# Means of the heads' outputs: squares split for two rounded products, two steps later, in a gated recurrent decoder layer

## What was changed

The three plain fp32 matmuls of a head become six rounded ones, and they move from behind half 2 to behind half 4 of pair 1. For this:

- ScalarE copies the squares into a rounded tile sq_hi right behind the square, waiting for it. It is one instruction of 128x1032 per head.
- VectorE subtracts sq - sq_hi into the rounded tile sq_lo (`finish_low`), behind the low part of p = 6 and ahead of the four sums.
- TensorE multiplies sq_hi and sq_lo by a rounded copy of the ones, into the same banks. It now waits for the subtraction.
- The ones are cast once, on VectorE, ahead of the first group.
- sq_hi lies where ke lies, and sq_lo where vm lies. So `keys`, which writes ke for the next head, first waits for the means.

```
 def core_means(pe, k, s, h):
-    pe.wait_ge(s.squared, h * 1 + 1)
+    pe.wait_ge(s.squared, h * 3 + 3)
     pe.wait_ge(s.kt_used, h * 8 + 8)
     for t in range(NT):
-        pe.matmul(k.bank[MEAN_BANKS[t]][:, 0:TG], k.ones_h[:, :], s.sq[:, tg(t)], start=True, stop=True)\
+        out = k.bank[MEAN_BANKS[t]][:, 0:TG]
+        pe.matmul(out, k.ones_r[:, :], s.sq_hi[:, tg(t)], start=True, stop=False)
+        pe.matmul(out, k.ones_r[:, :], s.sq_lo[:, tg(t)], start=False, stop=True)\
             .then_inc(s.mean_ready, 1)
...
     act.activation(s.sq[:, :], s.qe[:, :], ACT.Square).then_inc(s.squared, 1)
+    act.wait_ge(s.squared, h * 3 + 1)
+    act.activation(s.sq_hi[:, :], s.sq[:, :], ACT.Copy).then_inc(s.squared, 1)
+
+
+def finish_low(dve, k, s, h):
+    dve.wait_ge(s.squared, h * 3 + 2)
+    dve.tensor_tensor(s.sq_lo[:, :], s.sq[:, :], s.sq_hi[:, :].bitcast(F32), ALU.subtract).then_inc(s.squared, 1)
...
         def beside_finish(half):
-            if half == 2 and kind != LRU:
+            if half == 4 and kind != LRU:
                 core_means(pe, k, s, j - 1)
...
+    dve.tensor_copy(k.ones_r[:, :], k.ones_h[:, :]).then_inc(s.zeroed, 1)
...
     dve.wait_ge(s.key, j * 1 + 1)
+    wait(dve, s.mean_ready, j * 3)
     dve.tensor_copy(s.ke[:, SEQ:T], s.f[:, SEQ:T])
...
         pair_low(dve, k, s, j, 1, 6)
+        finish_low(dve, k, s, h)
         sums(j + 1, 0, range(4))
```

More of the change, by code:

```diff
@@ L1631, in plain_vector @@
         dve.memset(s.sc[n][:, :], 0.0).then_inc(s.zeroed, 1)
+    dve.wait_ge(s.zeroed, 1)
+    dve.tensor_copy(k.ones_r[:, :], k.ones_h[:, :]).then_inc(s.zeroed, 1)
     for kappa in (0, 1):
@@ L2156, in core_pair @@
         if first:
-            act.wait_ge(s.zeroed, 5)
+            act.wait_ge(s.zeroed, 6)
         else:
@@ L2287, in core_pair @@
                 dve.memset(tile[:, :].bitcast(F32), 0.0).then_inc(s.zeroed, 1)
-            dve.wait_ge(s.zeroed, 5)
+            dve.wait_ge(s.zeroed, 6)
         else:
@@ L2354, in recurrent_pair @@
         if kind == LAST_HGRN:
+            finish_low(dve, k, s, j - 1)
             dve.wait_ge(s.qe_ready, HEADS)
@@ L2363, in recurrent_pair @@
             finish_vector(dve, k, s, j - 1)
-            dve.wait_ge(s.zeroed, 6)
+            dve.wait_ge(s.zeroed, 7)
         else:
@@ L2855, in build @@
     k.ident, k.ones_d, k.ones_h = (k.consts[:, n, :] for n in range(3))
+    k.ones_r = Region(fixed.at - 4 * P, fixed.at).put("ones_rounded", [P, P], F32R)
     k.mask = fixed.put("mask", [P, P], U8)
@@ L2992, in build @@
     k.mid.sg = r.put("sg", [P, T], F32)
+    k.mid.sq_hi = Region(r.at, end).put("sq_hi", [P, T], F32R)
     k.mid.ke = r.put("ke", [P, T], F32)
@@ L2995, in build @@
     k.mid.vm = Region(r.at, end).put("vm", [P, DEC, P], F32R)
+    k.mid.sq_lo = Region(r.at, end).put("sq_lo", [P, T], F32R)
     k.mid.sq = r.put("sq", [P, T], F32)
```

## The computation

```
def layer(...):
    ...
    oA, s_new = hgrn2_chunked(qh, logf, kk, vin, s_hgrn)
    oA = oA * lax.rsqrt(jnp.mean(oA * oA, axis=-1, keepdims=True) + EPS)
    oA = oA.reshape(B, T, HGRN_V) * o_norm.astype(f32) * jax.nn.silu(gout.astype(f32))
    ...
```

## Baseline

| what | value |
|---|---|
| median of 3 runs | 2479.34 (2477.33 to 2480.98) |
| the profiled execution | 2479.22 |
| its span in the trace | 2477.4 |
| TensorE busy | 99% |
| VectorE busy | 69% |
| ScalarE busy | 52% |
| GpSimd busy | 7% |
| granted TensorE clock, mean | 0.997 of full |

### Profiler output for the unedited kernel

How to read it: one execution, slowest core, us unless ns; L and a number is a source line. 1 busy time by engine, 2 the same in 40 slices (tenths; PEclk the granted TensorE clock), 3 DMA queues, 4 the chain that set the end, 5 groups by cost and what they waited for, 6 DMA issues and landing times.

```text
span 2477.4 us, 51670 instructions
## 1 busy us (share of the span) xinstructions
PE 2448.9 (99%) x19353; PEld 2422.5 (98%) x19353; DVE 1715.5 (69%) x2895; ACT 1294.4 (52%) x2203; POOL 178.0 (7%) x210
## 2 busy tenths in 40 slices
PE   9999999999999999999999999999999999999998
PEld 7999999999988999999999999999999999999997
DVE  7776677777688777777676776453586776677677
ACT  4455555555456666666666665221434555555553
POOL 0011111111130000000000000000200111111110
PEclk9999999999999999999999999999999999999999
DMA  3345555555631222112322226423113555555555
GB/s 125 120 107 125 124 122 119 119 125 122 156 147 38 77 69 86 60 60 69 121 78 93 85 72 219 148 95 120 35 53 112 124 122 121 124 123 124 124 124 188
DMA packets 78567, 271.08 MB, mean 109 GB/s; under 512 B 8320, under 2 KB 12800, under 8 KB 77952
## 3 DMA queue, kind: packets, MB, share of 16 engines
q1 hardware_dynamic: 55424, 185.11, 21.7%
q0 software_dynamic: 23040, 84.55, 18.0%
HBM read 154.86 MB, written 114.77 MB: 109 GB/s over the span
## 4 chain that ended last, share of the span: by engine, by line
PE 91%; DVE 4%; DMA 2%; ACT 2%; issue 1%; SPq 0%; ACTq 0%; DVEq 0%
PE banks L149 29%; PE banks L150 29%; PE banks L151 28%; DMA x_sum<-f_part 1%; DMA raw<-w_slabs 1%; DVE mix_blk_lo L502 1%; PE banks L1779 1%; PE banks L1753 1%; PE banks L1723 1%; PE banks L1739 1%; PE banks L1749 1%; PE banks L1747 0%; DVE mix_blk_f L478 0%; ACT mix_blk_hi L494 0%; ACT mix_u_hi L1386 0%
## 5 line engine op out<-in xcount | busy, mean ns | idle before, releaser
L149 PE MATMUL banks<-f_blk_hi,f_u_hi 128*128 128x258 f32 x2496 | 707.1, 283 | 3.2 <-DVE f_blk_lo L502 2.5
L150 PE MATMUL banks<-f_blk_lo,f_u_hi 128*128 128x258 f32 x2496 | 706.4, 283 | 0.0
L151 PE MATMUL banks<-f_blk_hi,f_u_lo 128*128 128x258 f32 x2496 | 705.5, 283 | 0.0
L149 PE MATMUL banks<-mix_blk_hi,mix_u_hi 128*128 128x258 f32 x1808 | 519.6, 287 | 2.9 <-DVE mix_blk_lo L502 1.8
L150 PE MATMUL banks<-mix_blk_lo,mix_u_hi 128*128 128x258 f32 x1808 | 511.6, 283 | 0.0
L151 PE MATMUL banks<-mix_blk_hi,mix_u_lo 128*128 128x258 f32 x1808 | 510.7, 282 | 0.0
L149 PEld LDWEIGHTS banks<-f_blk_hi,f_u_hi 128*128 128x128 f32 x2496 | 472.1, 189 | 5.0 <-issue 2.7
L151 PEld LDWEIGHTS banks<-f_blk_hi,f_u_lo 128*128 128x128 f32 x2496 | 471.9, 189 | 0.0
L150 PEld LDWEIGHTS banks<-f_blk_lo,f_u_hi 128*128 128x128 f32 x2496 | 471.7, 189 | 0.1
L149 PEld LDWEIGHTS banks<-mix_blk_hi,mix_u_hi 128*128 128x128 f32 x1808 | 342.7, 190 | 5.7 <-DVE mix_blk_lo L502 2.6
L150 PEld LDWEIGHTS banks<-mix_blk_lo,mix_u_hi 128*128 128x128 f32 x1808 | 342.5, 189 | 1.0 <-issue 0.2
(11 more groups left out here) (287 smaller groups left out, 4395.1 us busy)
## 6 DMA issues: line engine op xcount, KB each, us to landing
raw<-w_slabs SPq DMA_DIRECT2D x220, 512.0 KB, 3.5
x_sum<-f_part POOLq DMA_DIRECT2D x126, 516.0 KB, 7.8
x_sum<-f_snap POOLq DMA_DIRECT2D x18, 516.0 KB, 10.0
x_sum<-x POOLq DMA_DIRECT2D x16, 516.0 KB, 5.6
x<-x_sum SPq DMA_DIRECT2D x16, 516.0 KB, 8.0
sg_kept<-sgt SPq DMA_DIRECT2D x8, 1032.0 KB, 5.9
sgs<-sg_kept SPq DMA_DIRECT2D x16, 516.0 KB, 4.7
x<-x_t SPq DMA_DIRECT2D x8, 516.0 KB, 8.5
```

The costliest lines, as they stand in the source:

```text
L149: pe.matmul(out, wh, xh, start=start, stop=False, skip_group_check=chained)
L150: pe.matmul(out, wh, xl, start=False, stop=False, skip_group_check=chained)
L151: return pe.matmul(out, wl, xh, start=False, stop=stop, skip_group_check=chained)
```

## Expected

TensorE, busy 99% of the span, was taken as the bound. Loop heads +5.52, head 0 +0.81, head 7 -1.70 and cast +0.20 gave +4.8 on 2479.22: 2484.1 us, with an eight-in-ten range of 2481 to 2492.

## Measured

The edit hardly moved the run time (+0.17%).

| | before | after |
|---|---|---|
| median of 22 runs each | 2478.00 (2475.34 to 2480.98) | 2482.06 (2479.95 to 2485.88) |
| ratio after / before | | 1.0017 [1.0011, 1.0023] |
| profiled execution | 2479.22 | 2481.41 |
| its span | 2477.4 | 2479.3 |

The change costs about 4.1 us: resolved, but inside the 0.2% that the prediction called no change. The forecast of 2484.1 was 2.0 too high and the range 2481 to 2492 holds the time. One execution of the last experiment's kernel ran at a granted clock of 0.555 throughout and took 3953.74; it is left out of the median given there.

The account below looks back on a forecast made before the run.

Parts of the forecast that it names:

- The products: On TensorE, six rounded products take 0.95 where three fp32 means took 1.74: 0.79 saved per head.
- The price from branch B: Six rounded products of 344 columns, seen elsewhere in the same trace from 1209.81 to 1210.76, taken as 0.95.
- The copy on ScalarE: The sq_hi copy (1.07) and its wait (0.04) delay the table load, logarithm and snapshot queued behind it by 1.11.
- The wait: TensorE waits 1.64 for the snapshot before half 4 in loop heads 1 to 6, making each +0.92.
- restart: After a wait, TensorE's next product comes 0.19 behind the first instead of 0.12: 0.07 lost.
- Head 0: The first head has a little more room before half 4: wait 1.53, sum +0.81.
- Head 7: Last head: no wait at half 4, today's 0.84 wait at half 8 goes; -1.70, or -0.8 if the chain is late.
- VectorE and the rest of ScalarE: VectorE's 1.22 subtraction, the vb mix, keys' wait and ScalarE's later logarithms delay nothing; 0.1 a head if wrong about logarithms.
- The cast: Casting the ones once on VectorE before the first group lies on the path: +0.2, between 0 and 0.25.
- the rival of the falling clock: TensorE's clock drops after the new waits, 1.7 each: 2496 if all seven, 2490 if half; chance 0.25.
- The other two rivals: Lost time returns at the turn's vb wait (2481.9, chance 0.08); no wait at half 4 (2472.2, chance 0.05).
- The bar set for the last: For the no-wait-at-half-4 rival: coming out level needs a wait below 0.72, so a copy costing 0.2, not 1.1.

Follow-up runs that it names:

- the last experiment's kernel: Kernel with snapshot 0 ahead of the copy and the cast moved, plus ScalarE's copy of vb ahead of the last u_hi copy: 2467.42, ratio 0.9958.
- the old place: The changed kernel with the six rounded products back behind half 2: 2484.74, ratio 1.0019 against before.
- the full second copy: The changed kernel with ScalarE's copy into sq_hi made twice, one after the other: 2496.27, ratio 1.0069 against before.
- the cast moved: The changed kernel with snapshot 0 ahead of the sq_hi copy, and the ones cast inside the first group behind VectorE's memsets: 2469.67, ratio 0.9967 against before.
- the move alone: The kernel before with its three plain fp32 means behind half 4, not half 2; no split, copy or subtraction: 2482.28, ratio 1.0011.
- half a copy more: The changed kernel with a second copy into sq_hi of the first 516 columns only: 2490.85, ratio 1.0052 against before.

## Afterwards

### Why the prediction came out as it did

**The products.** Predicted 0.95 for six, measured 0.95: 0.79 saved a head. The price from branch B held.

**The copy on ScalarE.** Predicted a shift of 1.11 (1.067 and an own wait of 0.04). Measured from 856.86 + 1.06 = 857.92 to 857.96, 0.04, and 1.07; the snapshot starts 4.44 behind the square's start and not 3.34, a shift of 1.10. One reading behind the 0.04 was wrong: instructions on ScalarE do not keep 0.02 at least. In the earlier trace rows the snapshot starts at 861.60, while the logarithm ahead of it ends at 860.63 + 1.06 = 861.69. The copy, which waits for the square, starts 0.04 behind its end.

**The wait.** Predicted 1.64 a loop head, measured 1.51; restart predicted 0.07, measured 0.10 (half 4 takes 863.47 - 861.93 = 1.54 and not 1.44). **The term that was mis-sized is the time from the snapshot's end to TensorE's start**: I took 0.15 from head 7, which lies outside the loop, and inside it is 0.05. Outside it is 0.15 again, in head 0. Its rows of ScalarE and then TensorE:

```profile
807.22 0.58 ACT L1418 ACTIVATE mix_snap<-banks 128x516 f32<-128x516 f32 x1
```

```profile
806.32 0.28 PE L151 MATMUL banks<-mix_blk_hi,mix_u_lo 128*128 128x258 f32 x1
...
807.95 0.36 PE L149 MATMUL banks<-mix_blk_hi,mix_u_hi 128*128 128x258 f32 x1 [1.35 <-ACT mix_snap L1418]
```

The snapshot ends at 807.80 and TensorE starts at 807.95. This makes 0.10 of the 0.13 by which the wait was too long. A loop head therefore costs 0.83 and not 0.92, 0.5 less over six.

**Head 0.** Predicted wait 1.53 and +0.81. Measured: half 4 was reached at 806.44 and started at 807.95, 1.51, and +0.80 with its restart of 0.08 (its means start at 809.47).

**Head 7.** Predicted no wait at half 4, and just no wait at half 8, by 0.11. Measured, ScalarE's second snapshot and TensorE's half 7 and half 8 (their first products):

```profile
1193.54 0.58 ACT L1418 ACTIVATE mix_snap<-banks 128x516 f32<-128x516 f32 x1
```

```profile
1192.94 0.28 PE L149 MATMUL banks<-mix_blk_hi,mix_u_hi 128*128 128x258 f32 x1
...
1194.38 0.28 PE L149 MATMUL banks<-mix_blk_hi,mix_u_hi 128*128 128x258 f32 x1
```

The snapshot ends at 1194.12 and TensorE, 0.15 after that, would have been let go at 1194.27; it comes at 1194.38. The room is the predicted 0.11. From half 5 of head 6 to branch B's first product TensorE needs 1211.67 - 1136.37 - 0.95 = 74.35, and needed 1209.81 - 1129.13 - 4.62 = 76.06 (4.62: the means and two halves): -1.71, predicted -1.70.

**VectorE and the rest of ScalarE.** Predicted hidden. VectorE in group 2:

```profile
859.06 1.23 DVE L1901 TENSOR_TENSOR sq_lo<-sq,sq_hi 128x1032 fp32r<-128x1032 f32 x1 [1.37 <-ACT sq_hi L1896]
...
862.74 0.69 DVE L1426 TENSOR_TENSOR vb<-banks,mix_snap 128x516 f32<-128x516 f32 x1
...
869.06 1.23 DVE L1694 TENSOR_TENSOR ke<-ke,f 128x1024 f32<-128x1024 f32 x1 [1.02 <-ACT ke L1659]
```

The subtraction ends at 860.29, before half 4; the mix ends at 863.43, ahead of half 6; and the multiply in keys waits for ScalarE's exponential, not for the means. The second snapshot made no wait.

**The cast.** Predicted +0.2. The times do not show it: the runs with and without it on the path overlap. The traces hint at half of that: from the mixer's first product to the product behind the wait for the turned keys it is 59.12, 59.14 and 59.15 in after, the old place and the full second copy, and 59.01 with the cast moved, four executions in which the clock stayed up in that stretch.

**The sum.** 6 x 0.83 + 0.80 - 1.71 = +4.1, which is what the medians show; predicted +4.8 with the cast. Of the 2.0 by which 2484.1 was too high, 0.7 is this sum, and 1.2 is its base: the profiled 2479.22 lies 1.2 above the later median of 2478.0. The lower end of 2482.5 that the prediction gives for its terms does not follow from them: 0.05 a head on the products, 0.02 on the copy's own wait in seven heads and no cast reach down to 2483.4. The release and the base, which erred, had no ends, and the measured 2482.06 lies below both figures; it is the slack of the stated range, down to 2481, that holds it.

**The chances.** "Slower by over 0.2%" was given more than "within 0.2%", and the smaller came. The forecast lay on that edge; what tipped the chances was the rival of the falling clock, at 0.25. After gaps of 1.35 it fell in none of seven heads. The other two rivals fell as argued: nothing came back at the turn, and the snapshot was held behind the copy. The bar set for the last, a wait below 0.72, is that of one head; with the -1.70 of head 7 and the cast the kernel comes out level at a wait of 0.72 + 1.5 / 7 = 0.93.

### What to carry to other kernels

When an engine that is not the bottleneck gets one more instruction, look at what is queued behind it and who waits for that; here 1.07 us on an engine that is 52% busy cost more than the products it made possible saved. Moving work later on the bottleneck also takes away the cover of the wait that it stood in front of. Before giving such a change up, look for an instruction in the same queue whose input is ready earlier: the snapshot ahead of the copy and the logarithm turned +4.2 into -7.7.

### What was not expected of the hardware

**After gaps of about 2 us the clock falls in some heads and not in others.** Counted over the heads of four kernels, one profiled execution each, with TensorE standing still ahead of half 4: after 0.27 (the move alone) 0 of 7 heads, after 1.35 (after) 0 of 7, after 2.02 (half a copy more) 2 of 7, after 2.45 (a whole copy more) 4 of 7. The granted clock was then 0.57 to 0.63 in the next 4 us, that is mostly the lower of the two levels, and each fall cost 1.5 to 1.7 by these windows. What decides between heads with the same gap stays open. The Trainium skill ("TensorE: Matmul & The Clock Gate", section "Why this matters for your kernels") names a longer gap than any of these as harmful; these runs disagree.

The standstill of 2.2 ahead of group 1, from which the prediction took its price, is of the same kind: the clock fell behind it in eight of the nine profiled executions, and in that with the whole copy more it did not, as the stretch of the earlier trace rows shows there:

```profile
772.00:774.00 2.00, 2.00 (x19) 2.00 (x19) 2.00 (x4) 1.60 (x5) 0.00 (x0) 1.00 0.01 4
```

In that place the 1.7 was clock lost and not time: from the product behind the standstill to the next product of qe and s for which TensorE waits in both executions it is 9.14 in after, with the fall, and 9.08 here, without it.

**The same release takes 0.05 us inside the program's loop and 0.15 outside it** (861.88 to 861.93 in head 1, 807.80 to 807.95 in head 0), for the same pair of instructions. In the four kernels that wait for the snapshot at half 4 it is 0.05 to 0.06 in each of heads 1 to 6, and 0.14 to 0.15 in head 0. The cause was not looked for.
